# Gated DeltaNet layer on 8 cores: chain hops, convolution taps and the block solve take other half levels, and the prologue's round trips change queue

## The chip, the cores and the metric

The kernel runs as one program on the 8 cores of one Trainium2 chip. Each core computes 64 of the 512 tokens of the output and gets a window that ends with them, so that no core talks to another. The metric is the time of the slowest core in device microseconds. Engines are called TensorE (PE in the profile), VectorE (DVE), ScalarE (ACT), GpSimd (POOL) and SyncE (SP, here only a queue that issues DMAs).

## The reference, cut to what matters

One layer on x (512 x 1024, float32): `x += gdn_mixer(rmsnorm(x)); x += swiglu(rmsnorm(x))`, then a last rmsnorm. The mixer:

```python
qkv = silu(causal_depthwise_conv((h @ w_in)[..., :4096], conv_w))   # 4 taps
q, k = l2norm(q), l2norm(k)              # 8 heads of 128, each used by 2 value heads
beta = sigmoid(b); g = -exp(a_log) * softplus(a + dt_bias)
# per head, chunk by chunk:
L   = strict_tril((k*beta) @ k.T * decay)
u,w = solve(I + L, [v*beta, k*beta*exp(gc)])          # unit lower triangular
# then a scan over the chunks, with state S:
v_new = u - w @ S
o     = (q*exp(gc)) @ S + tril(q @ k.T * decay) @ v_new
S     = S*exp(g_last) + (k*exp(g_last - gc)).T @ v_new
o = o * rsqrt(mean(o*o) + eps) * norm_w * silu(z);  return o @ w_out
```

## The kernel before, in words

Tokens are cut into NT = 4 tiles of 128. The 16 value heads are worked in 8 groups g of two heads (a = 0, 1) that share a key head. In all parts the order on each engine is written out by hand, one engine at a time; nothing is planned by a cost model. Engines meet at counting semaphores.

**Group g, half levels.** The inverse of the 128x128 unit triangular matrices is built from 16x16 diagonal blocks (solved on VectorE) by NL = 4 levels of doubling, and each level is done for head a = 0 and head a = 1: HALVES = 8 halves, n = 0 to 7. In half n TensorE multiplies with `pmat` (written by VectorE, L1797; for n = 0, 1 by `spread_solved`, L1684), lines L987 and L994, and ScalarE copies the result to `yr` (L1359). In a half there are two named places for other work of TensorE: "half{n}" ahead of the products and "mid{n}" behind them; behind the halves come "window0" to "window4".

**Filling.** At each place TensorE takes items of the weight stream (`fill`, `project_kv`, L746; three matmuls each: the product in a high and a low part): 8 items are one tile of 128 key or value columns. GpSimd splits each tile's weights into high and low part (L702, L704), in units of 4 items; before the unit of items 8 to 11 it masks the decay rows of group g + 2 (`mask_rows`, L532 to L535), and for that it waits for their DMA. In group 7 the items are heads of the output projection (`project_out`, L796), one per "half" place. A tile is written to SBUF by VectorE (`evac_kv`, L1515), and TensorE can't go on to the next tile in that bank before.

**The chain.** While group g is in its halves, the scan of group g - 1 over its 4 tiles runs in hops t: z (L920) multiplies with the inverse, ScalarE copies it to `zbuf` (L1332); s (L927) makes the state's update, VectorE writes `state` (L1740, L1742); k (L899) multiplies keys with the state, VectorE forms the remainder `rbuf` (L1729), which the next z reads; o (L942) is the output. `HOP_AT` says at which place each hop stands. TensorE and VectorE issue s and k, TensorE and ScalarE z. I write k1 for hop k of tile 1, and so on.

**Beside the halves.** VectorE does in `beside_level(n)`: `keep_own_decay` (n = 0, 1), the three later convolution taps of the values, both heads at once (V_TAPS, L1561), the block solve of group g + 1 (SOLVE_PARTS, L1619, L1624), and the three later taps of the keys of group g + 2 (K_TAPS). The first tap of each is a scaled copy on ScalarE (`first_taps_v`, L1276; `first_taps_k`, L1285, at half 4), and the second waits for it. The silu of the values is at halves 5 and 6, the exponentials of the decay (`decay`, L1261) at halves 3 and 4.

**Round trips.** The matrices of group g + 1 go to DRAM (`unsolved`, L562), come back as blocks with one block per partition (8 DMAs, L567), are solved, go out (`solved`, L573) and come back packed (8 DMAs, L576), after which `spread_solved` makes the first `pmat`. SP issues all of it, with the decay rows (L556) and the weights, in one order; it waits for each trip.

**Prologue.** The same for groups 0 and 1, with the projections of q (2 tiles) and z (4 tiles, NZ) between. On ScalarE the decay exponentials of group 1, which need the rows and GpSimd's mask, stand ahead of the silu of group 1's keys (L1241). On SP, `load_wide(0, 4)` and all behind it stand behind the round trips of group 0. In group 0 the output weights (4 x 2 MB, L625) follow the decay rows of group 2 in SP's order.

## Time and profile before

| | |
|---|---|
| median of 3 runs | 545.26 us (545.1 to 547.27) |
| profiled execution, own time | 543.32 us |
| its span, slowest core (6) | 541.5 us; the others 528.9 to 541.1 |
| busy: PE / DVE / ACT / POOL | 82% / 56% / 44% / 27% |
| granted TensorE clock, mean, core 6 | 0.926 |
| DMA | 82.17 MB, mean 152 GB/s |

The profile has a page for the whole span and answers to queries. A line of a timeline gives start and duration in us, the engine, the source line, the operation and what it writes and reads; in brackets stands how long the engine was idle before it and which instruction, by the semaphores, ended that. A busy TensorE is not one at its peak, as matmuls overlap. On this core the groups' halves begin at 96.65, 142.92, 192.39, 239.63, 287.24, 335.88, 384.40 and 420.85; the feed-forward part takes the time from about 475 to the end. L numbers are lines of the kernel before.

### The profile page before, as it was taken

What the parts mean: (1) busy time and instruction counts of PE and PEld (TensorE: products, weight loads), DVE (VectorE), ACT (ScalarE), POOL (GpSimd) and SP (SyncE); (2) the same over time, 40 slices, a digit from 0 to 9 for tenths busy, and PEclk for the clock granted to TensorE, in tenths of its full rate; (3) what the DMA queues carried; (4) which work ended last, traced back from release to release, by engine and by line L of the source; (5) the groups of instructions that cost most, each with busy time, mean ns of one, the idle gap of its engine ahead of it and who ended that gap; (6) DMA issues with size and microseconds to landing.
All of it is one profiled execution on the core that took longest, in us unless ns stands there. A gap on an engine that the chain in (4) does not pass through costs nothing.

```text
span 541.5 us, 7005 instructions; the slowest of 8 cores (528.9 to 541.5 us)
## 1 busy us (share of the span) xinstructions
PE 441.8 (82%) x2439; PEld 319.4 (59%) x2439; DVE 304.5 (56%) x680; ACT 240.7 (44%) x603; POOL 146.3 (27%) x141
## 2 busy tenths in 40 slices
PE   1999539877868967885996788869698789899996
PEld 1757226656757856774885667658587456433332
DVE  2974357492688559658865965785685525200000
ACT  3536051557335644664574447446527434112111
POOL 2731050364054306415430641462401010000000
PEclk9999959979887997999799889889989789999999
DMA  8946566695330131122014112111103956989991
GB/s 203 350 159 228 187 219 234 183 337 218 96 101 10 40 122 40 50 78 82 10 41 121 40 48 80 44 47 41 45 1 87 364 201 191 347 318 345 341 367 51
DMA packets 30194, 82.17 MB, mean 152 GB/s; under 512 B 19344, under 2 KB 20304, under 8 KB 26704
## 3 DMA queue, kind: packets, MB, share of 16 engines
q1 hardware_dynamic: 30160, 81.73, 45.7%
q8 instruction: 20, 0.33, 0.2%
q14 instruction: 14, 0.11, 0.1%
HBM read 76.70 MB, written 5.01 MB: 151 GB/s over the span
## 4 chain that ended last, share of the span: by engine, by line
PE 49%; DVE 29%; DMA 8%; issue 6%; ACT 5%; SPq 1%; POOL 1%; DVEq 0%; ACTq 0%; POOLq 0%
PE bank L746 12%; PE bank L1133 7%; DVE blk_t L1619 6%; DVE va L1561 5%; PE bank L1154 4%; PE bank L994 3%; PE bank L899 3%; PE bank L781 3%; PE bank L796 3%; DVE amat L1594 3%; DVE pmat L1797 3%; DMA dcmat<-decay_rows 2%; PE bank L1019 2%; DMA solved<-blk_x 2%; PE bank L987 2%
## 5 line engine op out<-in xcount | busy, mean ns | idle before, releaser
L1359 ACT CAST yr<-bank 128x256 fp32r<-128x256 f32 (+1 forms) x128 | 55.1, 483 | 139.4 <-PE bank L994 139.3
L746 PE MATMUL bank<-h_hi,wlo 128*128 128x512 f32 x192 | 93.3, 486 | 26.4 <-DVE raw L1515 12.8
L746 PE MATMUL bank<-h_hi,whi 128*128 128x512 f32 x192 | 80.5, 419 | 0.0
L746 PE MATMUL bank<-h_lo,whi 128*128 128x512 f32 x192 | 80.3, 418 | 0.0
L1561 DVE SCALAR_TENSOR_TENSOR va<-raw,cols,va 128x512 f32<-128x512 f32 x48 | 44.2, 947 | 46.2 <-ACT va L1276 46.2
L702 POOL CAST whi<-wraw 128x512 fp32r<-128x512 f32 x47 | 37.9, 806 | 117.6 <-PE bank L746 94.5
L704 POOL TENSOR_TENSOR wlo<-wraw,whi 128x512 fp32r<-128x512 f32 x47 | 65.1, 1384 | 3.8
L746 PEld LDWEIGHTS bank<-h_hi,wlo 128*128 128x128 f32 x192 | 40.1, 209 | 39.2 <-DVE raw L1515 17.6
L899 PE MATMUL bank<-state,kf 128*128 128x256 f32 x42 | 18.3, 526 | 41.8 <-DVE state L1742 24.1
L994 PE MATMUL bank<-yr,pmat 128*128 128x256 f32 (+1 forms) x256 | 45.8, 306 | 1.7 <-DVE pmat L1797 1.7
L746 PEld LDWEIGHTS bank<-h_hi,whi 128*128 128x128 f32 x192 | 39.1, 204 | 9.4
L994 PEld LDWEIGHTS bank<-yr,pmat 128*128 128x128 f32 x256 | 40.1, 215 | 5.1 <-DVE pmat L1797 2.1
L746 PEld LDWEIGHTS bank<-h_lo,whi 128*128 128x128 f32 x192 | 40.1, 209 | 4.7 <-issue 0.2
L987 PEld LDWEIGHTS bank<-pmat,yr 128*128 128x128 f32 x192 | 32.8, 218 | 14.0 <-issue 6.3
L532 POOL COPY qhat<-dcmat 128x128 f32<-128x128 f32 x7 | 3.3, 475 | 128.0 <-DMA dcmat<-decay_rows 128.0
L899 PEld LDWEIGHTS bank<-state,kf 128*128 128x128 f32 x42 | 7.7, 229 | 50.2 <-DVE state L1742 29.8
L987 PE MATMUL bank<-pmat,yr 128*128 128x128 f32 x192 | 31.5, 292 | 2.3 <-DVE pmat L1797 1.8
L1797 DVE TENSOR_TENSOR pmat<-bank,cst 128x512 fp32r<-128x512 f32 x48 | 32.6, 678 | 1.3 <-PE bank L994 0.9
L686 POOL TENSOR_TENSOR kdec<-ktok,cd 128x512 f32<-128x512 f32 x16 | 18.1, 1152 | 50.4 <-PE bank L927 50.4
L1133 PE MATMUL bank<-big,h 128*64 128x512 f32 x64 | 28.3, 595 | 0.0
L1729 DVE SCALAR_TENSOR_TENSOR rbuf<-bank,gates,vn 128x128 f32<-128x128 f32 x48 | 14.6, 346 | 22.8 <-PE bank L899 10.4
L1889 DVE TENSOR_TENSOR acts<-bank,sg 128x256 f32<-128x256 f32 (+1 forms) x6 | 2.4, 402 | 44.5 <-ACT sg L1446 44.5
(221 smaller groups left out, 849.9 us busy)
## 6 DMA issues: line engine op xcount, KB each, us to landing
big<-in_wide_tiles SPq DMA_DIRECT2D x6, 2048.0 KB, 14.6
wraw<-in_kv_tiles SPq DMA_DIRECT2D x23, 512.0 KB, 3.7
late<-in_ffn_tiles SPq DMA_DIRECT2D x5, 2048.0 KB, 15.7
big<-in_out_tiles SPq DMA_DIRECT2D x4, 2048.0 KB, 21.0
big<-in_ffn_tiles SPq DMA_DIRECT2D x4, 2048.0 KB, 11.3
dcmat<-decay_rows SPq DMA_DIRECT2D x8, 512.0 KB, 4.0
unsolved<-amat SPq DMA_DIRECT2D x8, 512.0 KB, 4.1
last<-in_ffn_tiles SPq DMA_DIRECT2D x2, 2048.0 KB, 13.4
```

The source lines that it names most:

```text
L702: nc.gpsimd.tensor_copy(whi[slot][:, :, :], wraw[n % RAW_RING][:, ks, :]).then_inc(hi_ready, 1)
L704: nc.gpsimd.tensor_tensor(wlo[n % RAW_RING][:, ks, :], wraw[n % RAW_RING][:, ks, :], whi[slot][:, :, :].bitcast(F32), ALU.subtract).then_i ...
L746: mm = nc.tensor.matmul(bank[stream_bank(st)][:, :], w, r[:, k, :], start=(k == 0 and j == 0), stop=(k == KD - 1 and j == 2))
L899: mm = nc.tensor.matmul(chain_in, kf[g % KF_RING][:, t, :], state[:, :, :].rearrange("p a i -> p (a i)"), start=True, stop=True)
L987: mm = nc.tensor.matmul(b4[a][:, t, :], yr[:, a, t, 1, :], pmat[:, a, t, :], start=True, stop=True)
L994: mm = nc.tensor.matmul(dst, pmat[:, a, t, :], src, start=True, stop=True)
L1133: mm = nc.tensor.matmul(bank[c % 3][j * OWN:(j + 1) * OWN, 0:width], h2[:, k % HALF, k // HALF, :], slot[:, k, cols], start=(n == 0), stop ...
L1154: mm = nc.tensor.matmul(bank[Y_BANK][hf * OWN:(hf + 1) * OWN, :], acts[:, k0 + k, :], by_rows(slot)[:, k, hf * COLS:(hf + 1) * COLS], star ...
L1359: op = nc.scalar.copy(yr[:, a, 2 * hf:2 * hf + 2, 0:parts, :], pair[:, :, 0:parts, :])
L1561: nc.vector.scalar_tensor_tensor(out=acc, in0=src, scalar=cw[:, g, 1 + tile, j:j + 1], in1=acc, op0=ALU.mult, op1=ALU.add).then_inc(done i ...
L1619: nc.vector.tensor_tensor(tmp, wide(first), wide(second), ALU.mult).then_inc(solve_step, 1)
L1797: nc.vector.tensor_tensor(pmat[:, a, :, :], b4[a][:, :, :], over_tiles(LEVEL0 + i - 1), ALU.mult).then_inc(pm_done, 1)
```

## The change

Four things change: the places of hops z and k, the places of the value taps with their first taps, the number of parts of the block solve, and in the prologue the queue and the order on ScalarE. `evac_z` no longer applies the silu; it is applied once to all of `sz` in group 0.

```diff
-HOP_AT = {("z", 0): "half0", ("s", 0): "half1", ("k", 1): "mid1", ("z", 1): "half2", ("s", 1): "half3", ("k", 2): "mid3",
-          ("z", 2): "half4", ("s", 2): "half5", ("k", 3): "mid5", ("z", 3): "half6", ("o", 3): "half7"}
+HOP_AT = {("z", 0): "mid0", ("s", 0): "half1", ("k", 1): "start2", ("z", 1): "mid2", ("s", 1): "half3", ("k", 2): "start4",
+          ("z", 2): "mid4", ("s", 2): "half5", ("k", 3): "start6", ("z", 3): "mid6", ("o", 3): "half7"}
-V_TAPS = (1, 2, 3)
+V_TAPS = (0, 1, 2)
-SOLVE_PARTS = (3, 4, 5)
+SOLVE_PARTS = (3, 4, 5, 6)
# load_rows, load_blocks and load_solved take the queue as an argument. SyncE, prologue:
-            load_rows(0)
+            load_rows(sp, 0)
             ...
             load_wide(3, 3)
-            load_blocks(0)
-            load_rows(1)
             sp.wait_ge(big_used, 1)
             load_wide(0, 4)
             load_kv_tile(5)
-            load_solved(0)
             sp.wait_ge(big_used, 2)
# TensorE, in the half levels:
                     fill(f"half{n}")
+                    chain_at_step(f"start{n}")
                     pe.wait_ge(pm_done, g * HALVES + n + 1)
# ScalarE, evac_z: ACT.Silu becomes ACT.Copy. Prologue:
             for a in range(2):
                 take_unit(0, a)
                 take_a(0, a)
+            load_blocks(act, 0)
+            load_rows(act, 1)
+            act.preload_act_table_set(SILU_SET)
+            silu_k(1)
+            act.preload_act_table_set(NLE_SET)
+            evac_q(1)
+            take_keys(1)
+            evac_z(0)
+            load_solved(act, 0)
+            for c in range(2):
+                evac_qt(c)
             for a in range(2):
                 for first in range(0, NT, DECAY_TILES):
                     decay(1, a, first)
-            act.preload_act_table_set(SILU_SET)
-            silu_k(1)
-            evac_q(1)
-            take_keys(1)
-            evac_z(0)
-            for c in range(2):
-                evac_qt(c)
             for n in range(1, NZ):
                 evac_z(n)
-            act.preload_act_table_set(NLE_SET)
# ScalarE, group g:
+                for a in range(2):
+                    first_taps_v(g, a)
                 for n in range(HALVES):
                     ...                                   # copy of yr
                     for kind, t in HOP_AT:
-                        if g > 0 and kind == "z" and HOP_AT[kind, t] == f"half{n}":
+                        if g > 0 and kind == "z" and HOP_AT[kind, t] == f"mid{n}":
                             hop(g - 1, kind, t)
-                    if n < 2:
-                        first_taps_v(g, n)
                     ...
                     if g == 0 and since == 1:
+                        nc.scalar.activation(sz[:, :, :], sz[:, :, :], ACT.Silu).then_inc(sz_done, 1)
# VectorE, solve: part 2 ends behind its first product and sum, part 3 does the second pair.
# VectorE, prologue:
-            for part in range(3):
-                solve(0, part)
             evac_kv(0, 2)
+            for part in range(4):
+                solve(0, part)
# VectorE, in the half levels:
                     if n > 0:
                         chain_at_step(f"half{n - 1}")
                         evac_with(f"mid{n - 1}")
-                        chain_at_step(f"mid{n - 1}")
                     evac_with(f"half{n}")
+                    chain_at_step(f"start{n}")
                     beside_level(n)
```

## Rows read from the trace of the kernel before

**Rows 1.** The page, chain that ended last: share of the span by engine.

```profile
PE 49%; DVE 29%; DMA 8%; issue 6%; ACT 5%; SPq 1%; POOL 1%; DVEq 0%; ACTq 0%; POOLq 0%
```

**Rows 2.** Timeline of PE, group 2: start, us, engine, line, operation, [idle before].

```profile
192.39 0.50 PE L746 MATMUL bank<-h_hi,wlo 128*128 128x512 f32 x1 [1.69 <-DVE raw L1515]
...
200.59 0.70 PE L899 MATMUL bank<-state,kf 128*128 128x256 f32 x2 [2.42 <-DVE state L1740]
...
209.95 1.22 PE L899 MATMUL bank<-state,kf 128*128 128x256 f32 x2 [3.15 <-DVE state L1742]
210.60 0.99 PE L746 MATMUL bank<-h_hi,wlo 128*128 128x512 f32 x1
...
212.24 0.95 PE L987 MATMUL bank<-pmat,yr 128*128 128x128 f32 x4
...
223.21 0.39 PE L746 MATMUL bank<-h_hi,whi 128*128 128x512 f32 x1
223.45 0.55 PE L994 MATMUL bank<-yr,pmat 128*128 128x128 f32 x4
...
239.63 0.50 PE L746 MATMUL bank<-h_hi,wlo 128*128 128x512 f32 x1 [1.70 <-DVE raw L1515]
```

**Rows 3.** Timeline of DVE, group 2.

```profile
196.31 0.75 DVE L1561 SCALAR_TENSOR_TENSOR va<-raw,cols,va 128x512 f32<-128x512 f32 x1 [3.50 <-ACT va L1276]
...
211.20 0.61 DVE L1729 SCALAR_TENSOR_TENSOR rbuf<-bank,gates,vn 128x128 f32<-128x128 f32 x2 [0.71 <-PE bank L899]
...
215.78 1.17 DVE L1619 TENSOR_TENSOR blk_t<-blk_x,blk_u 64x512 f32<-64x512 f32 x1
...
221.31 1.21 DVE L1561 SCALAR_TENSOR_TENSOR kf<-raw,cols,kf 128x512 f32<-128x512 f32 x1
```

**Rows 4.** Timeline of SP's queue, group 2: start and time to issue.

```profile
198.90 0.34 SPq L556 DMA_DIRECT2D dcmat<-decay_rows  x1
...
217.70 0.45 SPq L573 DMA_DIRECT2D solved<-blk_x  x1
219.64 3.63 SPq L576 DMA_DIRECT2D packed<-solved  x8
```

**Rows 5.** Timeline of POOL, group 2.

```profile
202.40 0.34 POOL L532 COPY qhat<-dcmat 128x128 f32<-128x128 f32 x1 [14.29 <-DMA dcmat<-decay_rows]
...
207.25 1.28 POOL L704 TENSOR_TENSOR wlo<-wraw,whi 128x512 fp32r<-128x512 f32 x1
```

**Rows 6.** Timeline of ACT, group 2, half 4.

```profile
215.31 1.28 ACT L1261 ACTIVATE dcmat<-dcmat,gates 128x128 f32<-128x128 f32 x4
216.49 0.71 ACT L1285 ACTIVATE kf<-raw,cols 128x512 f32<-128x512 f32 x1
```

**Rows 7.** Timeline of DVE, end of group 6.

```profile
415.91 0.69 DVE L1684 TENSOR_TENSOR pmat<-packed,cst 128x512 fp32r<-128x512 f32 x1 [0.93 <-DMA packed<-solved]
```

**Rows 8.** Timeline of PE, group 7.

```profile
428.14 1.22 PE L899 MATMUL bank<-state,kf 128*128 128x256 f32 x2 [3.12 <-DVE state L1740]
...
449.54 0.66 PE L994 MATMUL bank<-yr,pmat 128*128 128x128 f32 x4
```

**Rows 9.** Busy time by stretch: PE, PEld, DVE, ACT, POOL, clock, DMA, GB/s.

```profile
428.00:436.00 8.00, 7.86 (x23) 3.77 (x23) 4.63 (x9) 1.35 (x3) 0.00 (x0) 0.50 0.84 346
```

**Rows 10.** Timeline of PE, prologue.

```profile
77.06 0.48 PE L818 MATMUL bank<-cst,kf 128*128 128x128 f32 x1 [15.36 <-ACT kf L1241]
```

**Rows 11.** Timeline of SP's queue, prologue and group 0.

```profile
73.35 0.45 SPq L573 DMA_DIRECT2D solved<-blk_x  x1
...
98.63 0.34 SPq L556 DMA_DIRECT2D dcmat<-decay_rows  x1
```

**Rows 12.** Timeline of DVE, prologue and end of group 0.

```profile
66.45 0.17 DVE L1635 TENSOR_SCALAR blk_x<-blk_a 64x8 f32<-64x8 f32 x1 [9.18 <-DMA blk_a<-unsolved]
...
87.33 4.79 DVE L1699 SCALAR_TENSOR_TENSOR qacc<-qraw,cols,qacc 128x64 f32<-128x64 f32 x24
...
134.58 0.69 DVE L1684 TENSOR_TENSOR pmat<-packed,cst 128x512 fp32r<-128x512 f32 x1 [9.83 <-DMA packed<-solved]
```

More of the change, by code:

```diff
@@ L429, in build @@
         qs_done = sem("qs_done")
+        sz_done = sem("sz_done")
         qsq_done = sem("qsq_done")
@@ L535, in mask_rows, with load_rows, load_blocks, load_solved @@
                 ops.tensor_tensor(dcmat[:, a, :, :], dcmat[:, a, :, :], over_tiles(UNSEEN), ALU.add).then_inc(arg_done, 1)
+        def load_rows(queue, g):
+            if g > 0:
+                queue.wait_ge(dg_done, 2 * g)
+            queue.dma_start(dcmat[:, :, :, :].rearrange("p a t i -> p (a t) i"),
+                         decay_rows[2 * NT * g:2 * NT * (g + 1), :].unsqueeze(0).to_broadcast([P, 2 * NT, P])).then_inc(rows_in, 16)
+        def load_blocks(queue, g):
+            queue.wait_ge(a_done, 2 * g + 2)
+            queue.dma_start(unsolved.rearrange("m x -> (m x)")[0:P * 2 * NT * P].rearrange("(p x) -> p x", p=P),
+                         amat[g % 2][:, :, :, :].rearrange("p a t i -> p (a t i)")).then_inc(unsolved_out, 16)
+            queue.wait_ge(unsolved_out, 16 * (g + 1))
+            blocks = unsolved[:, 0:BASE * 2 * NT * P].rearrange("m (r q i) -> m q r i", r=BASE, i=P)[:, :, :, 0:BASE]
+            for m in range(BLOCKS):
+                queue.dma_start(blk_a[m * 2 * NT:(m + 1) * 2 * NT, 0:BASE * BASE].rearrange("q (r i) -> q r i", i=BASE),
+                             blocks[m, :, :, :]).then_inc(blocks_in, 16)
+        def load_solved(queue, g):
+            queue.wait_ge(solve_step, SOLVE_STEPS * (g + 1))
+            queue.dma_start(solved, blk_x[:, 0:BASE * BASE]).then_inc(solved_out, 16)
+            queue.wait_ge(solved_out, 16 * (g + 1))
+            for m in range(BLOCKS):
+                queue.dma_start(packed[m * BASE:(m + 1) * BASE, :, :],
+                             solved[m * 2 * NT:(m + 1) * 2 * NT, :].rearrange("q (i j) -> i q j", j=BASE)).then_inc(packed_in, 16)
         block = ctx.enter_context(nc.Block())
@@ L1227, in evac_z @@
                 nc.scalar.activation(sz[:, 2 * n:2 * n + 2, :].rearrange("p g i -> p (g i)"),
-                                     bank[stream_bank(STREAM.index(("z", n)))][:, 0:2 * P], ACT.Silu, scale=rs_own).then_inc(own_evac, 1)
+                                     bank[stream_bank(STREAM.index(("z", n)))][:, 0:2 * P], ACT.Copy, scale=rs_own).then_inc(own_evac, 1)
             act.wait_ge(sums_in_bank, 1)
@@ L1663, in solve @@
                         summed(rows_of(blk_x, o + 4 * BASE, 4)[:, :, 0:4], tmps[s], True)
-                else:
+                elif part == 2:
                     after(13)
```

38 lines of the change are left out of this document (9 added, 29 removed).

## The prediction

> **What bounds the kernel now.** I read the chain of waits first, then the timelines of one group of heads on each engine, then prologue and last groups. In [rows 1] TensorE has 49% of the chain and VectorE 29%: no engine bounds the whole, they hand work to each other. A steady group (group 2) runs from 192.39 to 239.63, 47.24 us. TensorE idles in it: 1.69 us at its start, 2.42 before the chain's hop k1 and 3.15 before hop k2, both for a state that VectorE writes late [rows 2]. VectorE is late since it waited 3.50 us for ScalarE's first value tap [rows 3]; ScalarE had put that behind the copy of half level 0. From then on VectorE is nearly full up to half level 7, whose product starts at 223.45, 31.06 after the start. The remaining 16.2 us (the window) the change leaves in order, but for when the solved blocks arrive.
>
> Behind this lies a second limit, covered today. GpSimd splits the weights of stream items 8 to 11 only after it has masked the decay rows of the group after next. The rows are issued at 198.90, behind the group's round trip of `unsolved` and blocks in the same queue [rows 4]; they land and GpSimd starts at 202.40, and the split ends at 207.25+1.28 = 208.53 [rows 5]: 16.1 us after the group's start. TensorE wants that item at 210.60 [rows 2], so 2.1 us are spare. The chain starts from work ahead of the group, so the edits don't move it.
>
> **The change, part by part.** Times are of the profiled execution: span 541.5 within its own 543.32; the median of the runs is 545.26, 1.94 above. I sum differences and take them from the median.
>
> *First value taps ahead of half level 0, taps at halves 0, 1, 2.* The two ScalarE taps (about 0.75 each, as VectorE's in [rows 3]) fall into time in which ScalarE waits for TensorE anyway. VectorE starts about 3 us earlier. No instruction is added.
>
> *Hops: z from "half" to "mid", k from "mid" to "start" of the next half.* The hop z now has one fill before it, so that copy of half and hop are apart; k has two fills between it and its s, which cover VectorE's state. The stall of 2.42 goes. TensorE up to item 8: 8 fills of 0.7 (one matmul starts each 0.24 [rows 2]), 4 level products of 0.9 (four matmuls take 0.55, with P's four), 4 hops of 0.4 and k1 of 0.4: 5.6+3.6+1.6+0.4 = 11.2 us after the start, against 18.2 today. What is late next is GpSimd: item 8 is ready at 16.1 as today; I take 16.0. So TensorE idles nearly 5 us there. Worse, "start4" stands behind "half4"'s fill, so hop k2, which today does not wait for GpSimd, now does; it then holds VectorE, which processes k2 before part 1 of the solve. After today's stall of 3.15 the fill takes 1.64 (210.60 to 212.24) instead of 0.7, and k2's two matmuls 1.22, where k1's took 0.70 [rows 2]: the lower of the two clock levels (1.2 and 2.4 GHz). I take the same: k2 is done at 16.0+1.64+0.65 = 18.3, and VectorE's remainder starts at 18.4, against 211.20-192.39 = 18.8 today [rows 3].
>
> *Block solve in four parts (halves 3 to 6).* The second half of the last part, 215.78 to 217.70 [rows 3, 4], 1.9 us, goes behind hop k3. Ahead of k3 that gives 1.9 back only if VectorE has nothing else to wait for. It has: key tap 2 of half 5 waits for ScalarE's first key tap, which ends at 217.20 today, behind the decay on ScalarE [rows 6]. Counted from k2's remainder: TensorE needs about 1.4 for half 4, 1.3 for a fill and 0.8 for z2 (slow), then ScalarE 0.4+1.2+0.7: 5.8 us; VectorE would be there after 4.2. So 1.6 of the 1.9 is lost in this wait. From the remainder to half 7: 5.8, key tap and matrix 1.3, state 0.55, k3's round 1.0, remainder and attention 0.9, the moved part 1.8, key tap 1.1 (1.21 in [rows 3]), matrix 0.6 = 13.1 us. Half 7 starts at 18.4+13.1 = 31.5, against 31.06: a steady group of this kind loses about 0.5 us. Ends: -2 if the clock stays high after the wait at item 8, +3 if it also falls in the wait for half 7 (TensorE is ready there about 2.4 us before VectorE). Five groups (1 to 5) are like this: +2.5.
>
> *Solved blocks in the window.* Today they leave at 217.70, and the packing is issued from 219.64 for 3.63 [rows 4]: about 7.5 us from end of solve to matrix. Now the solve ends 1.9 before half 7, so they are there 5.6 behind it, and VectorE needs them only 8 behind it. Cost 0 in groups 1 to 5.
>
> *Group 6* has no decay rows, no key taps, and item 8 is split early, so it runs without the GpSimd limit: half 7 would be 5 us earlier. But the solve, now in half 6, ends only about 0.7 earlier than today, and today VectorE already waits for the packed blocks at 415.91 [rows 7]. The gain stops there: 0.7 to 2.2, I take 1. TensorE idles instead.
>
> *Group 7 (last).* Today TensorE idles 3.12 before k1 at 428.14 [rows 8] and then works at half clock: 0.50 from 428 to 436 [rows 9]; half 7 starts at 449.54 [rows 8], 21.4 behind k1. The two taps ahead of half 0 cost ScalarE 1.5 there, but VectorE's taps no longer stand between, so k1 comes 0.5 earlier. Its fill and state rounds then no longer meet: each k has one fill before it. At full clock from k1 on: 5 level products (0.9, the last 0.5), 5 fills of 1.0, 8 hops of 0.4 and some short waits: 13.3 us instead of 21.4. That is 8 less; the clock may be down at first from the idle time in group 6, which makes it 3. I take 6. The feed-forward part behind it moves along, since its first loads wait for this group's steps.
>
> *Prologue.* Today TensorE waits 15.36 us, until 77.06, for silu of the keys of group 1 [rows 10], since ScalarE first waits for decay rows. Now the silu comes before, about 67. But ScalarE also issues 19 DMAs (unsolved, 8 blocks, rows, solved, 8 packed) and waits out both round trips. ScalarE-issued DMAs are in no row; by SP's they cost 0.34 to 0.45 each [rows 4], together 7 us of ScalarE, at worst twice that. The solve ended at 73.35 [rows 11] after blocks at 66.45 [rows 12]; now z0 has to be copied first, about 75.4. Then 1.9 to 3.4 out, 3.63 for the packing, 0.8 for the q copies, 2.9 for the decay, on VectorE 3.6 for decay, unit and spread, and 6.1 for the q convolution (4.79 for 24 of its 32 [rows 12]): 94.3 to 95.9, then a tap pair. So the rows for group 2 leave at 96.5 to 98, against 98.63 today [rows 11]. In this time TensorE idles ahead of z1, which needs the q copies' bank. The load counts, since the output weights (8 MB) queue behind it, and the solved blocks of group 1 queue behind these: VectorE waits 9.83 us for them, until 134.58 [rows 12]. What group 0 gains in its halves is lost in that wait. Prologue and group 0: -0.5, from -2 to +5. `evac_z` with Copy instead of Silu and one silu of 128x1024 (about 1.1 us) in group 0 costs nothing: ScalarE waits there.
>
> The upper end of +5 is a slow arrival of the blocks. The page "DMA: Bandwidth & Descriptors" of the Trainium skill (Rules for kernel authors) says that spreading DMAs over SP and ScalarE brings no bandwidth, since both run on the same engines and interleave; it only saves issue time. No row here shows two queues, and by that rule the small packets of the blocks would share with big weights that today are issued behind them.
>
> Sum: -0.5 (prologue, group 0) +2.5 (groups 1 to 5) -1 (group 6) -6 (group 7) = -5. Predicted: 545.26-5 = 540.3 us.
>
> **The rivals.**
> 1. *The clock falls at half 7 in each of groups 1 to 5.* For it: a wait of 2.4 us now stands just before the window, whose first 9 us TensorE sets; against: today's 2.42 before hop k1 in group 2 left the clock at full (0.70 for k1 [rows 2]). Price: a spell at half speed costs some 2.3 us, five times 11.5. It decides from three of the five groups on (6.9 against the 5 of the sum). -5+11.5 = +6.5: 551.8 us, slower than before.
> 2. *The last group gains nothing.* TensorE's idle time at the end of group 6 puts the clock down and it stays down, as it did for 8 us from 428 [rows 9]. Then group 7 gives 1 instead of 6, and the sum is 0: 545.3.
> 3. *The blocks come late in the prologue.* ScalarE's queue interleaves with 6 MB of weights that SP, no longer held, issues from 42 us on. For it: the big loads are then in flight together with the small ones; against: SP's bulk is over at about 74. Blocks at 73 instead of 66.45 put all behind them 5 us later: 545.3.
> 4. *GpSimd is no limit.* If item 8 were ready when TensorE asks, half 7 would start up to 5.3 earlier in five groups (25.7 behind the start), -26 in place of +2.5: 511.8, and 520 if the packed blocks stop part of it. Against: [rows 5] and the order of GpSimd's loop.
>
> **How the numbers follow.** Chances: forecast 0.50 (own range 536 to 545), rival 1 0.20, rival 2 0.17, rival 3 0.07, rival 4 0.06. The range runs from 532 to 551: it leaves out rival 4 and half of rival 1. Differences of under 0.5% (2.7 us) can't be told from none in this kernel. Faster (under 542.5): four fifths of the forecast, rival 4 and a little of 2 and 3: 0.53. Slower (over 548): nearly all of rival 1 and edges: 0.23. Between: 0.24.
>
> **What would show it.** In the profile after: no wait at k1; in groups 1 to 5 TensorE waits 4 to 5 us at item 8 for GpSimd's split, with k2 right behind it, and VectorE waits for the first key tap. Half 7 is 31 to 32 us behind a group's start. In group 6 VectorE waits longer than today for packed blocks. Group 7 takes about 15 us from k1 to half 7 at a clock near 1. The silu of group 1's keys ends near 67. I am wrong if steady groups shrink by over 2 us (GpSimd covered) or grow by over 2 (clock), or if group 7 still takes 20.

## The result and the profile after

The change makes the kernel slower: 566.72 us (559.79 to 567.58) against 545.48 (545.1 to 547.27), ratio 1.034, 95% interval 1.024 to 1.044. The forecast was 540.3 with a range up to 551. In some executions the cores of a die run at a lower granted clock and take longer; all ratios and means over executions leave these out, the medians don't (that of number 4 below above all).

Cores of the changed kernel, profiled execution (566.35 us): span and granted clock.

```profile
core 0: 532.7 us, clock 0.932
...
core 3: 556.3 us, clock 0.900
...
core 6: 533.2 us, clock 0.937
core 7: 564.6 us, clock 0.891
```

Before, all cores lay between 529 and 542. Now core 6, the slowest of before, is 8 us faster, and core 7 is 30 us slower. The metric is the slowest core. Over several executions the cores of the kernel before have a mean span of 538 us, and the slowest stands 6 to 7 us above it; in the changed kernel the mean is 547 and the slowest stands 16 above it. So half of the loss falls on every core, and half is the slowest core's distance from the others. The chain that ended last, by engine (against [rows 1]):

```profile
PE 42%; DMA 17%; DVE 16%; POOL 5%; SPq 4%; issue 4%; ACT 4%; ACTq 2%; DVEq 0%; POOLq 0%
```

VectorE's share of the chain has fallen from 29% to 16%; that of transfers has grown from 8% to 17%, and GpSimd's from 1% to 5%. I read the rest by the start of VectorE's `pmat<-packed`, which I call the group's spread (of the solved blocks, `spread_solved`). It comes once per group and cuts each core's span into periods. Core 6: 93.81 in group 0 (84.31 before), 140.85 in group 1 (134.58, [rows 12]), then periods of 40 to 49 us, on average 45.6 (before 46.9). Core 7: 96.82 and 147.33 (78.99 and 127.78), then five periods of 47.3 to 51.5 and one of 47.0 (before about 47.9 and 43.1). From that point in group 7 to the first feed-forward product takes 59.9 us on the mean of the cores instead of 65.2. So three things happened: up to the spread of group 1 the cores lost 6 to 20 us, the last group won 5, and the middle groups go either way, by core. On the mean of the eight cores, from spread to spread:

| stretch | before | after | difference | forecast |
|---|---|---|---|---|
| start to group 1's spread | 130.6 | 144.1 | +13.5 | -0.5 |
| groups 1 to 5 | 237.2 | 239.3 | +2.1 | +2.5 |
| group 6 | 43.5 | 44.0 | +0.5 | -1 |
| group 7 to the end | 124.2 | 119.1 | -5.1 | -6 |
| span | 535.5 | 546.5 | +11.0 | -5 |

*The prologue.* ScalarE's queue on core 6 (start, time to issue), then VectorE:

```profile
49.42 0.35 ACTq L548 DMA_DIRECT2D unsolved<-amat  x1
61.42 8.07 ACTq L553 DMA_DIRECT2D blk_a<-unsolved  x8
69.53 2.22 ACTq L542 DMA_DIRECT2D dcmat<-decay_rows  x1
82.61 0.50 ACTq L559 DMA_DIRECT2D solved<-blk_x  x1
84.60 3.69 ACTq L562 DMA_DIRECT2D packed<-solved  x8
```

```profile
73.91 0.17 DVE L1637 TENSOR_SCALAR blk_x<-blk_a 64x8 f32<-64x8 f32 x1 [20.07 <-DMA blk_a<-unsolved]
...
140.85 1.29 DVE L1687 TENSOR_TENSOR pmat<-packed,cst 128x512 fp32r<-128x512 f32 x2 [14.49 <-DMA packed<-solved]
```

The trip of `unsolved` takes 12.0 us (7.2 before), a block's issue 1.0 us (0.35 on SyncE), and blocks are used at 73.91 instead of 66.45 [rows 12]. The silu that should have come at 67 comes at 73, behind those issues, and TensorE waits for it until 73.75 instead of 77.06 [rows 10]:

```profile
73.75 1.12 PE L815 MATMUL bank<-cst,kf 128*128 128x128 f32 x4 [15.66 <-ACT kf L1239]
```

*A middle group* on core 6, TensorE and VectorE, starting at 247.80:

```profile
262.50 0.47 PE L743 MATMUL bank<-h_hi,wlo 128*128 128x512 f32 x1 [2.84 <-POOL wlo L701]
...
263.27 0.59 PE L896 MATMUL bank<-state,kf 128*128 128x256 f32 x2
...
275.99 0.66 PE L992 MATMUL bank<-yr,pmat 128*128 128x128 f32 x4 [1.61 <-DVE pmat L1800]
```

```profile
263.90 0.61 DVE L1732 SCALAR_TENSOR_TENSOR rbuf<-bank,gates,vn 128x128 f32<-128x128 f32 x2 [3.51 <-PE bank L896]
...
281.47 1.29 DVE L1687 TENSOR_TENSOR pmat<-packed,cst 128x512 fp32r<-128x512 f32 x2 [2.51 <-DMA packed<-solved]
```

The stall before k1 [rows 2] is gone, the one at stream item 8 has come with k2 right behind it, and half 7 is at 28.2 us (31.06 before). New is VectorE's wait for the packed blocks. What splits the cores is what TensorE does after the two waits. Busy time by stretch (columns as in [rows 9]), core 7 and then core 6; the first row of each is one whole group, the second the part from half 7 on:

```profile
245.79:297.10 51.31, 42.03 (x227) 35.15 (x226) 31.34 (x73) 26.10 (x67) 16.26 (x18) 0.87 0.19 57
...
291.30:300.00 8.70, 7.92 (x29) 6.00 (x30) 2.56 (x4) 2.12 (x5) 1.88 (x2) 0.50 0.29 70
```

```profile
236.91:281.47 44.56, 36.26 (x218) 29.85 (x217) 30.57 (x73) 25.65 (x67) 17.01 (x17) 0.96 0.21 65
...
276.00:284.00 8.00, 7.22 (x32) 5.71 (x33) 2.58 (x4) 2.59 (x6) 1.88 (x2) 0.62 0.29 76
```

On core 7 TensorE idles 3.85 us at item 8 and 2.26 at half 7. It runs 277.50 to 281.20, behind the first wait, at a mean clock of 0.54, and the window's first 8.7 us at the 1.2 GHz level (0.50). On core 6, after 2.84 and 1.61, the clock stays full behind the first wait, and in the window it is at 1.2 GHz for part of the time.

The clock accounts for the difference between the cores in the middle groups. From group 1's spread to group 6's, core 7 and then core 4:

```profile
147.33:399.08 251.75, 203.63 (x1100) 169.43 (x1101) 155.46 (x365) 123.03 (x310) 78.19 (x83) 0.85 0.19 58
...
145.56:375.01 229.45, 182.99 (x1103) 151.56 (x1104) 152.52 (x366) 122.80 (x310) 82.19 (x83) 0.95 0.21 63
```

As an estimate I call the length times one minus the mean granted clock the clock's share: 37 us on core 7 and 12 on core 4. What is left is 214.6 and 217.1 us, and 214.5 to 218.8 on all eight cores (before 215.1 to 217.5, with a clock's share of 19 to 24). That the waits cause the falls behind them is argued from their order in time.

### The profile page after: what moved, and what is told of

Same layout as the page of the kernel before. It is cut to its first block, busy times and chain, and to the rows that moved or that the text cites. A ratio compares the mean times of both kernels' runs of the same rounds, so it can differ in the third digit from the quotient of the medians.

```text
span 564.6 us, 7006 instructions; the slowest of 8 cores (532.7 to 564.6 us)
## 1 busy us (share of the span) xinstructions
PE 453.3 (80%) x2439; PEld 327.9 (58%) x2439; DVE 289.0 (51%) x680; ACT 244.0 (43%) x604; POOL 131.6 (23%) x141
## 4 chain that ended last, share of the span: by engine, by line
PE 42%; DMA 17%; DVE 16%; POOL 5%; SPq 4%; issue 4%; ACT 4%; ACTq 2%; DVEq 0%; POOLq 0%
PE bank L743 9%; PE bank L1131 7%; DMA unsolved<-amat 6%; DMA dcmat<-decay_rows 5%; PE bank L1152 3%; DMA solved<-blk_x 3%; SPq L553 3%; DVE blk_t L1621 3%; PE bank L992 3%; POOL dcmat L536 3%; PE bank L778 2%; DVE amat L1596 2%; PE bank L793 2%; PE bank L1017 2%; PE bank L1003 2%
## 5 line engine op out<-in xcount | busy, mean ns | idle before, releaser
L743 PE MATMUL bank<-h_hi,whi 128*128 128x512 f32 x192 | 83.2, 433 | 0.0
L743 PE MATMUL bank<-h_lo,whi 128*128 128x512 f32 x192 | 83.1, 433 | 0.0
L699 POOL CAST whi<-wraw 128x512 fp32r<-128x512 f32 x47 | 33.5, 714 | 147.1 <-PE bank L743 115.2
L701 POOL TENSOR_TENSOR wlo<-wraw,whi 128x512 fp32r<-128x512 f32 x47 | 62.3, 1325 | 3.8
L992 PE MATMUL bank<-yr,pmat 128*128 128x256 f32 (+1 forms) x256 | 46.8, 309 | 12.5 <-DVE pmat L1800 12.5
L992 PEld LDWEIGHTS bank<-yr,pmat 128*128 128x128 f32 x256 | 38.6, 213 | 16.4 <-DVE pmat L1800 15.5
L743 PEld LDWEIGHTS bank<-h_hi,whi 128*128 128x128 f32 x192 | 40.9, 213 | 10.0
L1563 DVE SCALAR_TENSOR_TENSOR va<-raw,cols,va 128x512 f32<-128x512 f32 x48 | 34.9, 769 | 4.5 <-ACT va L1274 4.5
L985 PEld LDWEIGHTS bank<-pmat,yr 128*128 128x128 f32 x192 | 30.1, 203 | 9.6 <-DVE pmat L1800 4.1
L1517 DVE TENSOR_TENSOR raw<-bank,rs_row 128x512 f32<-128x512 f32 x24 | 16.5, 688 | 21.6 <-PE bank L743 19.7
L1820 DVE SCALAR_TENSOR_TENSOR fmat<-bank,cst 128x512 fp32r<-128x512 f32 x16 | 10.8, 688 | 29.4 <-PE bank L1017 29.4
```

The costliest lines, as they stand in the source:

```text
L699: nc.gpsimd.tensor_copy(whi[slot][:, :, :], wraw[n % RAW_RING][:, ks, :]).then_inc(hi_ready, 1)
L701: nc.gpsimd.tensor_tensor(wlo[n % RAW_RING][:, ks, :], wraw[n % RAW_RING][:, ks, :], whi[slot][:, :, :].bitcast(F32), ALU.subtract).then_i ...
L743: mm = nc.tensor.matmul(bank[stream_bank(st)][:, :], w, r[:, k, :], start=(k == 0 and j == 0), stop=(k == KD - 1 and j == 2))
L985: mm = nc.tensor.matmul(b4[a][:, t, :], yr[:, a, t, 1, :], pmat[:, a, t, :], start=True, stop=True)
L992: mm = nc.tensor.matmul(dst, pmat[:, a, t, :], src, start=True, stop=True)
L1563: nc.vector.scalar_tensor_tensor(out=acc, in0=src, scalar=cw[:, g, 1 + tile, j:j + 1], in1=acc, op0=ALU.mult, op1=ALU.add).then_inc(done i ...
```

## The experiments

The eighteen kernels are numbered in this order; "the first run" in an expectation is number 1, and "the first of these three" in that of number 18 is number 16. Ratios are against the kernel before on the same chip. The last two columns are of the cores' spans: the mean of the eight cores (below, "the mean core") as a ratio to the same mean of the kernel before (single executions of one kernel differ in it by 1.6 us, standard deviation), and how far the slowest core stands above the mean (before: 6 to 7 us; changed kernel: 1.017 and 16 us). "Old prologue" is SyncE's and ScalarE's order of before.

| nr | kernel | median us | ratio [95%] | mean core | slowest above mean, us |
|---|---|---|---|---|---|
| 1 | changed, old prologue | 556.0 | 1.016 [1.005, 1.026] | 1.000 | 15 |
| 2 | changed, trips on SyncE, new order | 552.8 | 1.011 [1.007, 1.015] | 1.000 | 13 |
| 3 | before + changed prologue | 554.9 | 1.014 [1.010, 1.019] | 1.017 | 6 |
| 4 | nr 1 + mask later | 545.4 | 0.978 [0.972, 0.984] | 0.978 | 7 |
| 5 | nr 4 + old solve parts | 526.9 | 0.964 [0.960, 0.968] | 0.964 | 6 |
| 6 | nr 1 + k2 at mid3 | 557.0 | 1.018 [1.013, 1.023] | 1.010 | 12 |
| 7 | before + mask later | 544.0 | 0.995 [0.992, 0.999] | 0.995 | 7 |
| 8 | changed, SyncE's loads held | 559.5 | 1.015 [1.010, 1.021] | 1.007 | 11 |
| 9 | nr 5 + output weights behind packed | 541.0 | 0.986 [0.979, 0.993] | 0.985 | 8 |
| 10 | nr 1 + old solve parts | 538.6 | 0.980 [0.972, 0.988] | 0.982 | 6 |
| 11 | nr 5 + old taps (hops alone) | 553.7 | 1.000 [0.991, 1.008] | 0.998 | 8 |
| 12 | changed, mask later, old solve parts | 534.4 | 0.975 [0.970, 0.980] | 0.977 | 6 |
| 13 | nr 7 + taps | 522.8 | 0.958 [0.953, 0.963] | 0.958 | 5 |
| 14 | nr 5 + output weights spread | 515.6 | 0.944 [0.938, 0.950] | 0.943 | 6 |
| 15 | nr 5 + own decay early | 522.6 | 0.958 [0.954, 0.963] | 0.953 | 8 |
| 16 | nr 13 + spread + own decay early | 514.2 | 0.939 [0.931, 0.946] | 0.936 | 7 |
| 17 | before + taps | 528.0 | 0.968 [0.960, 0.975] | 0.963 | 8 |
| 18 | nr 16 + hops | 516.7 | 0.949 [0.941, 0.957] | 0.942 | 8 |

### The prologue: numbers 1, 2, 3, 8, 12

```diff
-            load_blocks(act, 0)
-            load_rows(act, 1)
...
-            load_solved(act, 0)
...
             load_wide(3, 3)
+            load_blocks(sp, 0)
+            load_rows(sp, 1)
             sp.wait_ge(big_used, 1)
             load_wide(0, 4)
             load_kv_tile(5)
+            load_solved(sp, 0)
```

This is the whole edit of number 2. Number 1 also puts ScalarE's and VectorE's order back; number 3 is the reverse, the changed prologue alone in the kernel before (with the single silu).

> The changed kernel with its prologue put back: SyncE carries group 0's round trips, ScalarE takes its old order (decays of group 1 first), VectorE solves before the third eviction. The moved hops, taps and solve part and the single silu stay. Theory A, the prologue costs most: VectorE's first spread of group 1 is back at 126 to 135 us on every core (140.9 to 147.3 in the changed kernel), and the time falls from 567 to 543 to 553. Rival, the middle groups alone cost the time: the first spread of group 1 moves back but the groups after it run at 51 us each on the slow cores, and the time stays at 557 or more. Second rival, both gone: 538 or less, which would say that the moves in the groups are a gain when they start at the old time.

> The changed kernel with group 0's round trips (unsolved and blocks, rows of group 1, solved and packed) issued by SyncE at their old places, ahead of its fifth wide tile. ScalarE keeps its new order (silu of group 1's keys ahead of group 1's decays) and VectorE its new one. Theory A, it is ScalarE's queue that costs: as the kernel with the whole prologue put back, within 3 us, the blocks landing near 66 us and group 1's spread at 125 to 136. Rival, it is the new order on ScalarE and VectorE: the spread of group 1 stays at 140 or later and the time within 4 us of the changed kernel's 567.

> The kernel before with the changed prologue alone (round trips of group 0 in ScalarE's queue, its new order, the third eviction ahead of the solve, the single silu): hops, taps and solve parts stand where they stood before. Theory A: group 1's spread 140 to 147 us, groups 1 to 6 at their old 48 us, last group at its old 57 to 58: 545.5 plus 6 to 20, so 552 to 565. Rival, the loss comes only with the moved hops (middle groups at 51 us): within 3 us of 545.5.

The three agree: the prologue is worth +1.4% on the old groups (3) and +1.9% on the changed ones (1.034 to 1.016), 8 to 10 us, and the new order by itself costs nothing (2: group 0's spread at 77 to 84, as before). It is ScalarE's queue. But number 1 is still 1.6% slower than before, so the groups lose too, and its expectation (543 to 553) was too low: group 1's spread came back only to 131 to 141. The mean core tells the two losses apart. The prologue costs every core 1.7% (3, and the changed kernel against 1) and leaves the slowest where it was, 6 us above the mean. In number 1 the mean core is as fast as before (1.000), and the whole loss is the slowest core's distance, 15 us instead of 6 to 7.

Is it that two queues interleave, or that ScalarE issues slowly? Number 8 lets the trips run without SyncE's bulk beside them:

```diff
+            sp.wait_ge(blocks_in, 16 * BLOCKS)
+            sp.wait_ge(rows_in, 32)
             sp.wait_ge(big_used, 1)
             load_wide(0, 4)
```

> The changed kernel, whole, with one edit: SyncE holds its fifth wide tile and what follows until group 0's blocks and group 1's rows have landed, so the round trips in ScalarE's queue meet the loads that they met in the kernel before in SyncE's own queue. Interleaving theory: the unsolved blocks' trip falls from 12 to about 7 us and the issue of the eight block transfers from 8.1 to about 3 us; group 1's spread returns most of the way, 130 to 138 us; 556 to 560. Rival, an issue from ScalarE is dear by itself: 8 us for the eight transfers stay; the rest of the loads then comes later as well, and the time is 566 or more.

```profile
49.43 0.34 ACTq L548 DMA_DIRECT2D unsolved<-amat  x1
56.98 3.07 ACTq L553 DMA_DIRECT2D blk_a<-unsolved  x8
60.09 0.35 ACTq L542 DMA_DIRECT2D dcmat<-decay_rows  x1
```

```profile
61.34 0.17 DVE L1639 TENSOR_SCALAR blk_x<-blk_a 64x8 f32<-64x8 f32 x1 [7.49 <-DMA blk_a<-unsolved]
84.36 2.20 DVE L1598 SCALAR_TENSOR_TENSOR amat<-bank,cc,dcmat 128x128 f32<-128x128 f32 x8 [15.26 <-ACT dcmat L1261]
```

Interleaving it is: the trip fell from 12.0 to 7.6 us, the eight issues from 8.07 to 3.07, and blocks are used at 61.3, earlier than in the kernel before. The time is that of number 1 (559.5, as expected; group 1's spread, at 134 to 144, came back less than expected). Of the 12.6 us on the blocks only 6 reach group 0's spread on this core (87.7): VectorE now waits 15.26 us for group 1's decays, which ScalarE does behind both trips. The page "DMA: Bandwidth & Descriptors" of the Trainium skill (Queues, rings and completion order) says that an engine takes turns between the queues it has work for, packet by packet; the trips of 12.0 and 7.6 us fit that. Why ScalarE's issues themselves take longer beside the bulk no run shows.

> The changed kernel whole, its round trips in ScalarE's queue too, with the two edits that helped: solve in its three old parts, rows masked one unit later. If the prologue's loss adds to the rest: 527 plus 8 to 11 (what it cost on top of both kernels so far), 535 to 538. If a faster steady state takes it up or makes it worse: within 3 us of 527, or over 541.

534.4 against 526.9: the prologue's loss adds to whatever the groups do (0.975 against 0.964, 6 us, somewhat less than the 8 to 11 expected).

### Mask and solve: numbers 4, 5, 6, 7, 10

Mask later (GpSimd splits item 8 before it masks the decay rows), and the old solve parts:

```diff
-                elif g >= 0 and part == 1 and g + 2 < GROUPS:
+                elif g >= 0 and part == 2 and g + 2 < GROUPS:
                     mask_rows(pool, nc.gpsimd, g + 2)
```

```diff
                     if n in SOLVE_PARTS and g + 1 < GROUPS:
                         solve(g + 1, SOLVE_PARTS.index(n))
+                        if n == SOLVE_PARTS[-1]:
+                            solve(g + 1, 3)
```

with `SOLVE_PARTS = (3, 4, 5)`.

> The changed kernel with the prologue put back as in the first run, and GpSimd masking the decay rows one weight unit later (behind the split that TensorE's ninth fill item needs, ahead of the one for its thirteenth). Theory B, the middle groups are bound by that split, which waits behind the mask and so behind the rows: TensorE's wait of 3 to 5 us in front of the ninth item and the third state product goes, the granted clock stays at its upper level, and the groups take 41 to 45 us on every core: 505 to 530. Rival, another wait takes its place (the packed blocks, whose round trip ends the window, or group g+2's decays that then come too late): within 5 us of the first run.

> The previous run (prologue put back, decay rows masked one unit later) with the block solve in its three old parts at half levels 3, 4 and 5, the last one whole at 5. Hops and taps stay moved. The theory on the solve: its last part at half level 6 sends the solved blocks about 2.5 to 3 us later, which VectorE waits for in every window (1 to 4 us, and 14 to 19 us in group 1 against 7 to 12 of the kernel before). With the part back, the wait for packed blocks is gone in groups 2 to 6 (under 0.5 us), group 1's spread comes 3 to 5 us earlier, and the time falls by 5 to 15 us below the previous run's 535, to 520 to 530. Rival, something else ends the window (the turned and evacuated results): within 3 us of 535. Second rival, VectorE is late at half levels 5 to 7 with the whole part, as in the kernel before: slower, 538 to 545.

> The changed kernel with prologue and solve parts put back, and the mask where it stands in both kernels: of the change only hops and value taps are left. With the first, fourth and fifth runs this makes a square: solve at 3 to 6 or at 3 to 5, mask early or late (556, 535, 527). If the two are independent: 527 plus 21, or 556 minus 8, about 548. If GpSimd's split and the late solve meet in one window and feed each other through the clock: 535 to 543.

> The kernel before, with one edit: GpSimd masks the decay rows one weight unit later. Control for the gain of the fourth run. If the split bounds the kernel before too (its half levels wait for it, 2 to 3 us in most groups), 535 to 541. If it is a wait that the moved hops made, or if the old stall at the second hop covers it, 543 to 547.

> The first run (changed kernel, prologue put back, mask at its place) with the third state product back at the middle of half level 3, ahead of the fill that waits for GpSimd's split. If the split is dear because this hop is queued behind it: TensorE's wait stays but VectorE's for the hop (3.5 to 4.5 us) goes, and the time falls by 8 to 15 us from 556. Rival, the split's wait costs by itself, and by what it does to the clock: within 4 us of 556.

The square: both as changed 1.016, mask later 0.978, solve back 0.980, both 0.964. Each edit alone gives 20 us, both together 28, so by the slowest core they are not independent. On the mean core they nearly are: 1.000, 0.978, 0.982, 0.964, so the edits give 12 and 10 us alone, and 20 together. What either edit takes away whole is the slowest core's distance from the mean, 15 us with both waits, 6 or 7 with one or none. (Number 4 fell less than its 505 to 530, and in number 5 group 1's spread didn't come earlier: 136 us on the mean, 135 in number 4.) In number 5 no wait for packed blocks is left in groups 2 to 6 on any core (1 to 4 us each in number 4), and all periods lie at 40 to 47.4 us; core 7 has 45.7 and less, where the changed kernel had 51. On the kernel before, the mask is worth 0.5%. Number 6 is a miss for my theory that the split is dear because k2 stands behind it, though the edit did have its effect. VectorE's wait for the hop goes as I said (on core 0, from 180 to 370 us, 22.2 to 5.3 us), and a wait for ScalarE's first key tap takes its place (0.8 to 11.0). The time of the slowest core stays, and the mean core is 1% slower, with a larger clock's share (31 us in groups 1 to 5 instead of 23) and less outside it (212 instead of 217).

### Taps and hops: numbers 11, 13, 17, 18

> The fifth run with the value taps back at half levels 1 to 3 and their first taps on ScalarE inside the half levels: of the change only the hops' places (and the single silu) are left, with the later mask. If the gain of the fifth run over the kernel before is the hops' (no stall at the second one, products and state off each other's way): 526 to 531. If it is the taps' (VectorE free for the later half levels): 536 to 543.

> The kernel before with the rows masked one unit later and of the change only the value taps (at half levels 0 to 2, their first taps on ScalarE ahead of the half levels); hops at their old places. It closes a square with three runs: neither moved 544, hops alone 549, hops and taps 527. If the taps are the gain by themselves (VectorE has three half levels less to carry behind half level 3): 526 to 532. If it needs both, because each unblocks what the other then waits for: 540 to 548, with the old stall in front of the second hop still there. A third possibility, 533 to 539: two thirds of it are the taps'.

```diff
-V_TAPS = (1, 2, 3)
+V_TAPS = (0, 1, 2)
...
+                for a in range(2):
+                    first_taps_v(g, a)
                 for n in range(HALVES):
...
-                    if n < 2:
-                        first_taps_v(g, n)
```

> The kernel before with the value taps alone moved, GpSimd's mask at its old place. Square of taps and mask: neither 546, mask alone 544, both 523. If the taps bring the gain and the later mask is a small help: 525 to 530. If the split that waits behind the mask becomes the bound as soon as the taps are early, as in the changed kernel: 533 to 540. If neither helps alone: 543 to 547.

This turned my account over. With the later mask and old solve: neither 0.995, hops 1.000, taps 0.958, both 0.964. The hops (with the single silu) alone lie outside every range that I had given for number 11. The taps alone take 17.6 us off the kernel before (17), with no other edit. VectorE's value taps from 180 to 370 us on core 6 (count, busy, mean ns, idle before them), before and in number 17, whose faster groups bring five more taps into the stretch:

```profile
L1561 DVE SCALAR_TENSOR_TENSOR va<-raw,cols,va 128x512 f32<-128x512 f32 x24 | 23.6, 1010 | 20.9 <-ACT va L1276 20.9
```

```profile
L1561 DVE SCALAR_TENSOR_TENSOR va<-raw,cols,va 128x512 f32<-128x512 f32 x29 | 22.1, 802 | 0.0
```

The wait for ScalarE, 20.9 us in four groups, is gone, and the taps are shorter too, on the mean. Before, the last pair ran beside GpSimd's mask, VectorE and then GpSimd:

```profile
249.11 1.41 DVE L1561 SCALAR_TENSOR_TENSOR va<-raw,cols,va 128x512 f32<-128x512 f32 x2
...
251.03 3.25 DVE L1561 SCALAR_TENSOR_TENSOR va<-raw,cols,va 128x512 f32<-128x512 f32 x2
```

```profile
250.74 2.99 POOL L535 TENSOR_TENSOR dcmat<-dcmat,cst 128x512 f32<-128x512 f32 x2
```

3.25 us for two taps that else take 1.41. The page "SBUF — State Buffer" of the Trainium skill (Who interferes with whom) says that a VectorE instruction with two SBUF inputs contends with a GpSimd instruction that reads SBUF, and that one blocks for the whole of the other; the row agrees (the two taps last 1.56 and 1.77 us, 0.74 alone).

TensorE's longest waits in the same stretch (us in total, times, longest): before, number 11 (hops alone, mask later), number 17 (taps alone). They are core 0's.

```profile
PE bank L899 <- DVE state L1742: 16.9, 8, 4.2
PE bank L746 <- DVE raw L1515: 9.9, 8, 1.7
PE bank L899 <- DVE state L1740: 9.7, 4, 2.4
```

```profile
PE bank L746 <- DVE raw L1517: 25.0, 12, 4.8
PE bank L899 <- DVE state L1743: 6.9, 4, 1.7
PE bank L899 <- DVE state L1745: 5.2, 4, 2.4
```

```profile
PE bank L745 <- POOL wlo L703: 16.6, 4, 4.6
PE bank L745 <- DVE raw L1515: 10.7, 9, 1.7
PE bank L898 <- DVE state L1743: 1.9, 3, 0.8
```

Moving the hops alone takes 14.5 us off the wait for the state (26.6 to 12.1) and puts 15.1 on the wait for VectorE's evictions: VectorE is as late as before, only another consumer meets it. Moving the taps makes VectorE early: the wait for the state goes to 1.9 with the hops where they were, and what is left is GpSimd's split, which the later mask then takes away (0.968 to 0.958). Core 2 shows the same of the hops (27.6 to 10.4, evictions 9.1 to 23.1); with the taps alone 8.7 of the wait for the state are left there, beside 7.7 for the split.

> The kernel of the first of these three with the hops at the changed places and the single silu (also the run with spread output weights, 516, plus the early own-decay copies). What the moved hops are worth when nothing else holds the groups: beside the first of these three, if the hops' places cost 2 to 5 us (523 against 527 in the pair with the output weights in group 0), it is 2 to 5 us slower, 513 to 518; if the pair's difference was noise, within 1.5 us; if the hops help once group 1 is early, faster.

Four pairs tell what the hops do, always with the single silu: 0.995 to 1.000, 0.968 to 0.980, 0.958 to 0.964, 0.939 to 0.949. Each single difference lies within its intervals, but all four are losses, and number 18 came out in the range for hops that cost 2 to 5 us. On the mean core they cost 2, 10, 3 and 3 us. The 10 are with the early mask (17 to 10): there groups 1 to 5 together take 13 us more, and group 7 up to the feed-forward part 2.5 less. What VectorE waits ahead of the remainders there is 7.8 us a group (mean of the cores), against 1.9 in number 17 and 4.1 with the later mask (5): k2 behind the fill that waits for GpSimd is dear, and the later mask makes it cheaper.

### Group 1's start: numbers 9, 14, 15, 16

> The fifth run (prologue put back, rows masked one unit later, solve in its three old parts; hops and taps moved) with SyncE issuing the four output weight tiles (8 MB) behind group 1's solved and packed blocks instead of ahead of them. Theory on group 1: VectorE waits 14 to 18 us there because the solved blocks' trip stands in one queue behind those 8 MB. Then the wait falls under 5 us, group 1's spread comes 9 to 13 us earlier (118 to 130 us), and the time falls from 527 to 514 to 520. Rival, group 1 waits for something that lies earlier (rows or blocks): the wait moves to another instruction in group 0 and the time stays within 3 us of 527.

Number 9 on core 2, SyncE's queue and VectorE:

```profile
133.28 3.35 SPq L635 DMA_DIRECT2D big<-in_out_tiles  x4
136.67 0.69 SPq L548 DMA_DIRECT2D unsolved<-amat  x1
165.18 3.44 SPq L553 DMA_DIRECT2D blk_a<-unsolved  x8
```

```profile
169.89 0.17 DVE L1637 TENSOR_SCALAR blk_x<-blk_a 64x8 f32<-64x8 f32 x1 [26.02 <-DMA blk_a<-unsolved]
```

A miss: slower than number 5 by 2.2%. It shows the cause all the same. 8 MB in front of a round trip cost it what they need to land, 28.5 us from the issue of `unsolved` to that of the blocks. In group 0 about half of that was covered (VectorE waits 14 to 18 us there in number 5). So one tile per group:

```diff
-                if g == 0:
-                    for n in range(NZ):
...
+                if g < NZ:
+                    s = (g + 2) % SLOTS
+                    sp.wait_ge(big_used, g + 3)
+                    sp.dma_start(flat_cols(big[s]), out_tiles[g * P:(g + 1) * P, :]).then_inc(big_in[s], 16)
```

> The fifth run (527) with the four output weight tiles issued one in each of the groups 0 to 3, behind the group's rows, instead of all four in group 0. The run with all four behind the packed blocks moved the stall of 14 us into the next group, made it 26 us there, and was 14 us slower: the 8 MB stood in front of that group's unsolved blocks instead. Theory: 2 MB at a place where the queue is otherwise idle land in 5 to 7 us, before the solved blocks are issued: the packed wait in group 1 falls from 14 to 18 us to under 4, group 1's spread comes at 117 to 126, nothing longer in groups 1 to 4, and the time is 513 to 519. Rival, 2 MB per group slow the round trips of blocks or rows in four groups by 3 us each: 522 to 528.

> The fifth run (527) with VectorE copying both halves of the own decay ahead of the value taps at half level 0, where SyncE waits for the second of them before it issues the rows of group g+2. In the runs with moved taps this copy stands behind taps that wait for ScalarE, 4 us later in group 0, and so do the rows, the output weights and the packed blocks of group 1. Theory: rows and output weights 4 us earlier, group 1's spread at 126 to 136 as in the kernel before, time 521 to 524. Rival, the groups are bound elsewhere and the rows' place costs nothing: within 2 us of 527.

With one per group, group 1's spread comes at 114 to 124 us (130 to 141 in number 5), 16 earlier on the mean. The period after it grows from 40 to 43 us to 44 to 47, and 11 us stay. The own decay early brings group 1's start back to 126 to 137, as forecast: in the runs with moved taps SyncE waits for that copy (3.7 us in number 5, core 0) before it issues rows and output weights. Its 0.5% in the time is at the edge of what the intervals tell; on the mean core it is 1.1%.

> The kernel before with four edits: value taps at half levels 0 to 2, rows masked one unit later, output weights one per group, own-decay copies ahead of the taps. Nothing else of the change. If the gains add: 523 (taps and mask), minus 10 for group 1's start (the spread of the output weights gave 527 to 516), minus 0 to 3 for the copies: 509 to 514. Rival, faster groups make the 2 MB loads collide with the round trips: 515 or more.

Numbers 16 and 14 (514.2 and 515.6) beat both kernels, by 6.1% and 5.6% of before; by the slowest core they can't be told apart.

## Where the prediction went wrong

- **The sum by rungs.** Before 1.000; taps 0.968 (17); hops and single silu 0.980 (10); moved solve part 1.016 (1); prologue 1.034. In us: -18, +7, +20, +10 (the second is within its intervals). On the mean core: -20, +10, +10, +9. I had written: taps "about 3 us earlier" but no own term, hops and taps -7 (groups 6 and 7), solve 0.5 in each of five groups, prologue -0.5.
- **Groups 1 to 5: right by luck.** +2.1 us on the mean core for my +2.5, but made of taps -16.2, hops +13.0, solve +5.7 and prologue -0.4 (mean of the cores in the profiles of 17, 10, 1 and the changed kernel). None of these four was in my sum at that size. On core 7 the five groups take 12.4 us more (251.8 for 239.3), about rival 1's price of 11.5.
- **First value taps.** Right in mechanism (VectorE had waited 3.50 us [rows 3]), and the largest term, but I let GpSimd's split and the key tap swallow it and so priced it at nothing.
- **Hops.** "The stall of 2.42 goes" held, and its cause failed: I had seen that VectorE is late but gave the cure to the hop's place; the taps alone cure most of it, and the hops add a loss. The wait for GpSimd at item 8 came as written, with the split ready 14.7 and 15.7 us after the start (I took 16.0) and waits of 2.8 and 3.9 us.
- **Solve.** By the slowest core this is the step that failed hardest. I wrote that the packed blocks are there 5.6 us behind half 7 and needed 8 behind it, "cost 0". They were there 5.5 behind it (281.47-275.99). But VectorE wants them 3.0 behind it (281.47-2.51-275.99), as the kernel before does in group 2: its product of half 7 starts at 223.45 [rows 2] and its matrix at

```profile
226.13 2.38 DVE L1684 TENSOR_TENSOR pmat<-packed,cst 128x512 fp32r<-128x512 f32 x2
```

  2.7 behind. That row was there to be read. The error of 5 us made a wait of 2.5 us in a group on core 6, 12.5 in five. Of the 20 us between numbers 10 and 1, about 8 to 10 fall on every core, and they are not the clock's: in groups 1 to 5 its share is 23 us in number 1 and 25 in number 10, and what is left goes from 209 to 217. The rest is the slowest core's distance from the mean, 6 to 15 us; why it grows there stays open.
- **Half 7 and the clock.** 28.2 us on core 6, 30.5 on core 7, for my 31.5: the estimate of the group was too slow and its window too fast. I took k2 at the lower clock, 1.22 us, with the remainder at 18.4; on core 6 it took 0.59, and the remainder starts at 16.1 (263.90-247.80). The wait for the first key tap, in which I lost 1.6 of the 1.9, is not there on core 6 and 0.64 us on core 7; it is real in number 6. Rival 1 (clock falls at half 7) named mechanism and place; it came true on the slow cores, at 51 us a group, and the slowest core sets the time. I had weighed it as if all cores went one way.
- **Prologue.** I chose -0.5 and kept +5 for late blocks (rival 3). On the mean core this is the largest miss, +13.5 us up to group 1's spread. Blocks were used at 73.91; rival 3 had 73. Its price was short: 8 to 10 us, since ScalarE's 19 transfers took 14.8 us to issue (my "at worst twice" 7), and everything on ScalarE came behind them. The rule of two interleaving queues stood in my text, and I took the other value: SyncE's bulk, over at about 74, was just what the trips met. 0.07 was too low a chance. The other 5 of the 13.5 are not the prologue's: with the taps alone (17) group 1's spread is 4.8 us late too. The moved taps stand ahead of the second own-decay copy, for which SyncE waits before it issues the rows (5.0 us on core 6). These left at 104.46, for my 96.5 to 98; number 15 takes the wait back.
- **Group 6.** VectorE waits longer for the packed blocks, as written (3.7 us on core 6, 0.9 before [rows 7]), but the gain of 1 did not come: +0.5.
- **Group 7.** -6 predicted, -5.3 measured (65.2 to 59.9 from spread to feed-forward), right in size. Half is the taps': 62.2 with hops alone, 61.8 with taps alone, 59.3 with both (5).
- **Rival 2** did not come: group 7 gained. **Rival 4** was wrong for this kernel, where TensorE waits for the split in every group shown.
- **Left open:** why the same program keeps the clock on one core and loses it on another.

## What to carry to other kernels

Before moving a consumer away from a stall, ask why the producer is late, and move what makes it late; in four pairs the moved consumers cost 2 to 10 us on the mean core, while the early value taps gave 3.2%. Where the slowest core is the metric, read the mean of the cores beside it: an edit can cost all cores alike, as the prologue here, or only drive them apart, as the groups. And when a wait goes and the time stays, look for the next wait on the same engine. For a step that is moved later, read off the row when its result is really first used, not when the stage ends. Small round trips and bulk loads belong in an order in which the bulk is behind the trip, or cut into pieces that land between two trips; a second queue doesn't put the trip ahead.

## What the runs showed of the hardware

- A ScalarE issue cost 0.38 us (3.07 for 8) or 1.0 us (8.07 for 8), by what SyncE had in flight; 14.8 us of ScalarE for 19 transfers.
- TensorE after waits of 3.85 and 2.26 us ran 8.7 us at 1.2 GHz on core 7; after 2.84 and 1.61 core 6 had a mean of 0.62 of full clock over 8 us. Behind a wait of 3.85 us core 7 also ran 3.7 us at 0.54; core 6 stayed full behind 2.84. In groups 1 to 5 the cores of the changed kernel differ by 22 us, and by 4 once the clock's share is taken off. Cores of one execution differ by 32 to 43 us, where those of the kernel before differ by 9 to 18.
- Two VectorE taps beside a GpSimd mask: 3.25 us for 1.41.
- 8 MB in one queue ahead of a small round trip: 28.5 us from its issue to that of the blocks; 2 MB per group instead took 11 us off the kernel.
